# A relative-bias table written once and skewed by an overlapping read

## The diff under test

The rows are written once for each head (12 rows of 384 values) instead of 128 times. The table is built with the distance rising along a row, so that partition p reads 256 values from offset p of the same row: rows of neighbouring partitions overlap in memory. The scores then read btab backwards along the keys.

```diff
-    skewed = nc.dram_tensor("skewed", [HEADS, P, SKEW], F32)
+    by_dist = nc.dram_tensor("by_dist", [HEADS, SKEW], F32)
...
-                for g in range(GROUPS):
-                    sp.dma_start(skewed[g * SLOTS_PER_GROUP:(g + 1) * SLOTS_PER_GROUP, :, :],
-                                 vals[:, g, :].unsqueeze(1).to_broadcast([SLOTS_PER_GROUP, P, SKEW])).then_inc(
-                        skew_out, 16)
+                sp.dma_start(by_dist[:, :].rearrange("(g s) u -> s g u", s=SLOTS_PER_GROUP), vals).then_inc(
+                    skew_out, 16)
...
-                sp.wait_ge(skew_out, 16 * GROUPS)
-                sp.dma_start(btab, bass.AP(skewed, P - 1, [[SKEW - 1, P], [P * SKEW, HEADS], [1, T]])).then_inc(
+                sp.wait_ge(skew_out, 16)
+                sp.dma_start(btab, bass.AP(by_dist, 0, [[1, P], [SKEW, HEADS], [1, T]])).then_inc(
...
-                :, :, 0:nk], scalar=HD ** -0.5, in1=btab[:, s::SLOTS_PER_GROUP, off:off + nk], op0=ALU.mult,
+                :, :, 0:nk], scalar=HD ** -0.5, in1=btab[:, s::SLOTS_PER_GROUP, T - 1 - off::-1], op0=ALU.mult,
...
-            dist = T - 1 - u
+            dist = u - (P - 1)
```

More of the change, by code:

```diff
@@ L408, in _ @@
                            ALU.mult).then_inc(wr_ready, 1)
-        pool.wait_ge(skew_out, 16 * GROUPS)
+        pool.wait_ge(skew_out, 16)
         pool.dma_start(pT, a["p"]).then_inc(pT_in, 16)
@@ L509, in weights_out @@
             else:
-                eng.wait_ge(skew_out, 16 * GROUPS)
+                eng.wait_ge(skew_out, 16)
             eng.activation(probT[:, 0:3 * nk], bank(5, 2)[:, 0:3 * nk], ACT.Copy).then_inc(pT_ready, 1)
```

## The computation

```python
dist = i + BLK - j                       # i: query in its block of 128, j: key
band = (dist >= 0) & (dist <= span)
bucket = _t5_bucket(np.clip(dist, 0, None) * dilation)
bias = jnp.transpose(rel_bias_g[bucket], (2, 0, 1)).astype(jnp.float32)
...
logits = jnp.einsum('bnqrhe,bnkrhe->bnrhqk', qb, kk).astype(jnp.float32) * (E ** -0.5)
logits = logits + bias[None, None, None]
```

## The kernel as it stood

| what | value |
|---|---|
| time, median of 3 runs | 1302.88 us |
| span of the profiled execution | 1305.9 us |
| TensorE busy | 1156.8 us (89%) |
| VectorE busy | 292.5 us (22%) |
| ScalarE busy | 218.7 us (17%) |
| DMA, mean over the span | 346 GB/s |
| written to memory | 3.41 MB |
| writes of the bias rows (3 of 768 KB), issued | 29.7 to 39.1 us |
| issue of the read of the skewed table (1536 KB) | 133.2 us, landed 7.9 us later |

### Its profile

The page is one execution under the profiler, slowest core; times in us unless marked ns, Lnnn a source line. Parts: engine busy times, 40 slices in busy tenths (PEclk is TensorE's granted clock), DMA queues, the critical chain, the costliest instruction groups (busy, mean ns, idle before and its releaser), DMA issues.

```text
span 1305.9 us, 12840 instructions
## 1 busy us (share of the span) xinstructions
PE 1156.8 (89%) x5328; PEld 621.8 (48%) x5328; DVE 292.5 (22%) x388; ACT 218.7 (17%) x277; POOL 30.8 (2%) x38
## 2 busy tenths in 40 slices
PE   6910599989999999999999999999999999999996
PEld 5810477877453453535345353435344343434355
DVE  3400354765012110101211010102111010101126
ACT  4500345533010110101011010101010110101024
POOL 1400000000000000000000000000000000000001
PEclk9965699999999999999999999999999999999999
DMA  9522723478799999999999999999999999999971
GB/s 301 140 25 48 277 111 120 154 279 322 289 421 422 421 422 422 422 422 422 422 422 422 422 422 422 422 422 422 423 422 422 422 422 422 423 422 422 423 330 49
DMA packets 63404, 451.74 MB, mean 346 GB/s; under 512 B 4199, under 2 KB 9463, under 8 KB 12088
## 3 DMA queue, kind: packets, MB, share of 16 engines
q1 hardware_dynamic: 61644, 446.45, 84.4%
q0 software_dynamic: 784, 2.65, 0.6%
q10 hardware_dynamic: 956, 2.36, 0.6%
HBM read 448.03 MB, written 3.41 MB: 346 GB/s over the span
## 4 chain that ended last, share of the span: by engine, by line
PE 65%; DMA 23%; another core or an unknown queue 5%; ACT 3%; issue 2%; DVE 2%; SPq 0%; DVEq 0%; POOLq 0%; POOL 0%; ACTq 0%
PE ps L1238 35%; DMA ring<-in_w_gate_up 22%; PE ps L1212 10%; PE ps L976 5%; PE ps L977 5%; PE ps L978 5%; PE ps L1283 2%; ACT stage L622 1%; ACT xt L605 1%; PE ps L1071 1%; PE ps L1048 1%; DMA ring<-in_w_in 1%; PE ps L1194 1%; ACT stage L625 1%
## 5 line engine op out<-in xcount | busy, mean ns | idle before, releaser
L1238 PE MATMUL ps<-ring,xt 128*64 128x512 f32 x2048 | 448.4, 596 | 16.2 <-DMA ring<-in_w_gate_up 16.2
L1238 PEld LDWEIGHTS ps<-ring,xt 128*64 128x64 f32 x2048 | 144.5, 137 | 312.8 <-issue 279.3
L1238 PE MATMUL ps<-ring,stage 128*64 128x512 f32 x1024 | 223.3, 593 | 6.9 <-ACT stage L622 6.9
L1238 PEld LDWEIGHTS ps<-ring,stage 128*64 128x64 f32 x1024 | 86.6, 137 | 137.4 <-issue 137.4
L976 PE MATMUL ps<-w_hi,x_hi 128*128 128x512 f32 (+1 forms) x192 | 75.8, 395 | 79.5 <-issue 76.0
L1212 PEld LDWEIGHTS ps<-late,xn 128*128 128x128 f32 x544 | 130.8, 334 | 13.6 <-issue 13.6
L1212 PE MATMUL ps<-late,xn 128*128 128x128 f32 x544 | 134.0, 405 | 0.0
L934 DVE TENSOR_TENSOR h<-h,ps 128x1024 f32<-128x1024 f32 x32 | 39.1, 1221 | 380.5 <-PE ps L1283 380.5
L920 DVE TENSOR_SCALAR work<-ps 128x512 f32<-128x512 f32 x32 | 22.0, 688 | 423.0 <-PE ps L1238 423.0
L616 ACT ACTIVATE work<-work 128x512 f32<-128x512 f32 x32 | 20.2, 630 | 544.8 <-DVE work L920 544.8
L689 DVE TENSOR_TENSOR w_lo<-ring,w_hi 128x2048 fp32r<-128x2048 f32 x31 | 74.0, 2388 | 54.2 <-ACT w_hi L455 54.1
(11 more groups left out here) (173 smaller groups left out, 703.4 us busy)
## 6 DMA issues: line engine op xcount, KB each, us to landing
ring<-in_w_gate_up SPq DMA_DIRECT2D x128, 2048.0 KB, 28.7
ring<-in_w_down SPq DMA_DIRECT2D x64, 2048.0 KB, 27.5
ring<-in_w_in SPq DMA_DIRECT2D x10, 2048.0 KB, 11.0
ring<-in_w_out SPq DMA_DIRECT2D x2, 2048.0 KB, 7.5
ring<-in_w_ple_gate SPq DMA_DIRECT2D x2, 2048.0 KB, 33.0
ring<-in_w_in SPq DMA_DIRECT2D x3, 1024.0 KB, 10.9
skewed<-stage SPq DMA_DIRECT2D x3, 768.0 KB
ring<-in_w_gmlp_out SPq DMA_DIRECT2D x1, 2048.0 KB, 7.8
```

The lines of the kernel that those rows point to most:

```text
L1238: last = eng.matmul(o[r, :], x[:, r], w[:, e, cw, n0:n0 + BLKN], start=False, stop=stop, skip_group_check=True)
```

## On the chip

Faster: a run takes 5.6% less time than it did.

The kernel takes 1230.18 us after the change (median of 4 runs, 1229.47 to 1230.71) against 1303.31 us before (median of 4, 1302.64 to 1306.54). The ratio is 0.9438, with a 95% interval of 0.9421 to 0.9455: faster by 73 us.

A forecast was written before the change was run, and what follows sets the result against it. The prediction took the wait for the bias table, behind the 2.36 MB broadcast write, to bound the kernel. Its sum was 1302.9 - 75.8 (gap) - 2.3 (lost clock) = 1224.8, about 1225 us, range 1219 to 1232 us.

The forecast's parts named there:

- The stall is on the path that sets the end: TensorE's 75.8 us gap delays the whole expert stage, as expert loads wait for slots that mixer work frees.
- The 37 GB/s between 64 and 131 us are the broadcast write: In the stall the DMA engines moved only 37 GB/s, read as the broadcast write of 2.36 MB.
- The gap of 75.8 us goes whole: TensorE's gap ending at 146.18 us vanishes, saving 75.8 us, plus some 2.3 us from the 0.77 clock behind it.
- VectorE can take up the scores when it comes free at 63.3 us: Scores start at 63.3 us; the same 5.1 us of steps end at 68.4, before TensorE runs dry at 70.4.
- A small write and the read have more than 20 us to spare: Values ready at about 30 us; small write and read (7.9 us before) finish over 20 us before the table is needed.
- The read could go row behind row: All 1,536 reads hit 18 KB, serialised under 16 GB/s; table lands after 141 us, about 1310 us; slower 0.02.
- Reading the table backwards costs nothing: Eight VectorE operations of about 1 us are touched, hidden behind matmuls; counted as nothing.
- The sum, 1224.8 us: Whole kernel: 1302.9 less 75.8 for the gap and 2.3 for lost clock gives 1224.8, so about 1225 us.
- The range, 1219 to 1232 us: Upper end: milder slow read or weight blocks meeting other loads; lower end: a shorter gap at 49 us. Faster 0.97.

## Looking back

### Why the prediction was right

The main cause of the gain is that the 128 copies of the table's rows were written out of four neighbouring partitions of SBUF, and such a write goes at 25 GB/s on about four DMA engines and at 28 on about 14, where the same write, cut into twelve, still gave 1295.8 us. 2.36 MB at that rate held back the queue and the table until 133 us, and TensorE, with nothing left to do, stood still for 75.8 us. The cause was tested by putting the same bytes in the same rows back into the changed kernel, ahead of the same weight block. Written out of partitions 0 to 3 they brought the stall back (25 GB/s, 1308.6 us). Out of partitions 0, 4, 8 and 12, still on about four DMA engines, they went at 100 GB/s (1240.1 us), and out of all 128 the kernel took 1227.7 us. So it is not the bytes as such that the change saved; it is where they came from. The change takes the write away almost entirely (18 KB are left), which removes this cost with everything that hung on it. The prediction had that step right, but it gave no reason for the slow write and counted its bytes.

By the Trainium skill, page "SBUF — State Buffer", section "Door 1: The DMA port swizzle", DMA reaches SBUF by 16 ports of some 27 GB/s; partitions 0 to 3 lie on one, 0, 32, 64 and 96 on two, 0, 4, 8 and 12 on four. The traces agree with it in each of the three cases: 25, 50 and 100 GB/s were measured.

Point by point:

- *The stall is on the path that sets the end, and the expert stage only moves.* Right. The first expert load came 76.8 us earlier, and from it to the end nothing changed (1024.6 us against 1024.8).
- *The 37 GB/s between 64 and 131 us are the broadcast write.* This reading was off. The write itself went at 25 GB/s. The mean is higher because most of block 4, whose issue was done at 109.5 us, moved in a short burst beside it, as a window of the kernel before shows:

```profile
110.00:113.00 3.00, 0.00 (x0) 0.00 (x0) 0.00 (x0) 0.00 (x0) 0.00 (x0) 0.50 0.93 248
```

- *The gap of 75.8 us goes whole, and some 2.3 us of lost clock with it.* Right in the trace. From the end of TensorE's short gap at about 50 us to the first expert load it was 281.15 - 50.92 = 230.2 us before and is 204.34 - 52.00 = 152.3 us after: 77.9 us, against 78.1 forecast. After the stall TensorE had been granted 0.77 of its clock for 10 us; it is now at 1.00 in that work.
- *VectorE can take up the scores when it comes free at 63.3 us, so it is 2 us ahead of TensorE.* This step missed. VectorE was free at 64.4 us and waited 1.53 us for the logits of TensorE, which before had long been there when the table came. The split ended at 70.94 us, and TensorE needed it at 71.32. The margin was 0.4 us and not 2; it was enough, so no time was lost.
- *A small write and the read have more than 20 us to spare.* This step missed in size. The write was issued at 30.8 us, but the read only at 40.6, and it landed at 54.3. VectorE came free at 64.4 us, so 10.1 us were to spare, which was enough.
- *The read could go row behind row, as all partitions read the same 18 KB.* This did not come true. The read landed after 13.7 us with block 4 and loads of GpSimd in flight beside it, and after 9.5 us where block 4 came behind it, against 7.9 us before, with the last part of block 4 still in flight.
- *Reading the table backwards costs nothing.* Right. The eight additions on VectorE take 0.557 to 0.959 us each after and 0.557 to 0.958 us before.
- *The sum, 1224.8 us, against 1230.2 measured.* It was off by 5.4 us. The terms of the sum were right for the profiled execution, but they were taken off the median. The profiled execution before has a span of 1305.9 us, 3.0 over the median of 1302.9; the profiled execution after has 1228.9 us, 1.3 under its median. In every run that lists both, the time is about 1.8 us longer than the span. So the profiled execution before took an estimated 1307.7 us, more than any of the four that were timed (1302.64 to 1306.54), and which of its stretches was longer stays open. The last 1.1 us is a later start, ahead of the change's place: ScalarE's first weight split begins at 11.13 us instead of 10.07. The change is not shown to cause it, for in four more kernels with the small write the split began at 10.02 to 10.64 us. In the spans the change saved 1305.9 - 1228.9 = 77.0 us; by the medians it is 73.1.
- *The range, 1219 to 1232 us.* The measured time lies in it, near its upper end. What the prediction named for that end, a slower read or weight blocks that meet other loads, cost nothing that the trace shows; the two terms above brought the time there. That the range held them was luck.

The prediction said that everything stopped on the bias table, and named ScalarE's wait for block 4 only beside it. That was half of it, and two runs show that half a remedy would not have done. With the table written small and early, but the slow copies still ahead of block 4, the kernel took 1308.6 us and ScalarE waited 82.2 us for block 4. With block 4 ahead of the slow copies and only the table late it took 1307.4 us and VectorE waited 79.4 us for the table.

What stays open: whether the kernel with the copies from all partitions (1227.7 us, ratio 0.9398 to 0.9465) is really faster than the kernel after (1230.2 us, ratio 0.9421 to 0.9455). The intervals overlap. Their profiled executions are 5.4 us apart, and by the traces this is spread over the kernel: TensorE ends its short gap at 50.03 us instead of 52.00, needs 1.5 us less from there to the first expert load (its granted clock between 52 and 58 us is 1.00 and not 0.72), and the rest is 1.9 us shorter. Why is not shown. The write as it stands after the change, 12 rows from the same four partitions, was not measured in a test of its own. In the kernel with the slow copies behind it, where SyncE waited for nothing else, the read was issued 10.1 us after it, with other loads in flight.

### What to carry to other kernels

When a DMA is slow, look at its rate beside its share: 25 GB/s at a share of 0.23 and 28 GB/s at a share of 0.88 were the same bytes out of the same partitions, so more engines on it were no cure, while other source partitions were. Small results that a matmul leaves in a few neighbouring partitions should leave SBUF once and be multiplied by the reading side, whose reads here spread over all 128 partitions; if they must be written many times, these runs suggest spreading them over partitions first, but what the spreading costs was not measured. And where a stall has two waits that end close together, as the table and block 4 did here, removing one shows next to nothing: find what both hang on.

### What the runs showed of the hardware that was not expected

- A write out of partitions 0 to 3 moves 25 GB/s on about 4 DMA engines and 27 to 28 GB/s on about 14: the engines beyond the first few are counted as busy and bring next to nothing.
- Distance between partitions is no measure of how well they share the load: 0, 32, 64, 96 gave 50 GB/s, and 0, 4, 8, 12 gave 100.
- A slow transfer on a queue also holds the engine that issues: the three writes of before held SyncE for 48.2 us, and the issue of block 4 behind them for 31.5 us more.
- 1,536 reads of 1 KB from rows that overlap in 18 KB of memory landed within 9.5 us of their issue in one kernel and 13.7 in another, with other loads in flight.
